# Row scores of the attention's second half inside preparation step 2, outputs of the first half in steps 0 and 1

### Which function is being tuned?

```python
def attend(q_blk):
    s = jnp.einsum('bkgqd,bksd->bkgqs', q_blk, k_t).astype(jnp.float32) * scale
    p = jax.nn.softmax(s, axis=-1).astype(v_t.dtype)
    return jnp.einsum('bkgqs,bksd->bkgqd', p, v_t)
...
def step(S, inp):
    w_t, k_t, v_t, r_t, kk_t, akk_t = inp
    S = (S * w_t[..., None, :]
         - jnp.einsum('zbhvk,zbhk->zbhv', S, kk_t)[..., None] * akk_t[..., None, :]
         + v_t[..., :, None] * k_t[..., None, :])
    return S, jnp.einsum('zbhvk,zbhk->zbhv', S, r_t)
```

### What was edited?

The nine outputs of the first half stand in steps 0 and 1 alone, and none in step 2. Row scores 4 to 7 of the second half are issued one by one: 4 at the end of step 1, 5 and 6 inside step 2, 7 at its end. The maxima follow them on VectorE: 4 at the end of step 1, 5 before the masking of the key products and 6 before the blocks are handed to GpSimd, 7 after that. In the second half's outputs, two stand one place earlier or later.

```diff
-WOVEN = ((0, ((0, 1), (2,), ())), (0, ((3, 4), (5,), ())), (0, ((6,), (7,), (8,))),
-         (1, ((0, 1), (2,), ())), (1, ((3, 4), (5, 6), ())), (1, ((7,), (8,), ())))
+WOVEN = ((0, ((0, 1), (2, 3), (4,))), (0, ((5,), (6, 7), (8,))), (1, ((), (), ())),
+         (1, ((0, 1), (2,), (3,))), (1, ((4,), (5,), (6,))), (1, ((7,), (8,), ())))
 # Attention.vector
         def step(i):
             R.alpha_masked(dve, i)
             R.decays(dve, i + 1)
+            if i == NSTEP - 1:
+                maximum(PAIRS + 1)
             R.keys_masked(dve, i)
             if i % NSTEP == NSTEP - 1:
                 R.own_masked(dve, i)
             if i + 1 < last:
                 R.scaled_keys(dve, i + 1)
+            if i == NSTEP - 1:
+                maximum(PAIRS + 2)
+            if i == NSTEP - 2:
+                maximum(PAIRS)
...
             if i == NSTEP - 1:
                 R.blocks_turned(dve, 0)
-                for n in range(PAIRS, 2 * PAIRS):
-                    maximum(n)
+                maximum(2 * PAIRS - 1)
                 finish(0)
 # Attention.tensor
-        def scores(kv):
-            if kv:
+        def scores(kv, us=range(PAIRS)):
+            if kv and us[0] == 0:
                 pe.wait_ge(self.a_p, NP * kv)
-            for u in range(PAIRS):
+            for u in us:
...
             R.alpha_products(pe, i)
+            if i == NSTEP - 1:
+                scores(1, (1,))
             for k in ks[0]:
                 output(kv, k)
             R.key_products(pe, i, True)
             for k in ks[1]:
                 output(kv, k)
+            if i == NSTEP - 1:
+                scores(1, (2,))
             if i % NSTEP == NSTEP - 1:
                 R.own_products(pe, i)
...
             for k in ks[2]:
                 output(kv, k)
+            if i == NSTEP - 2:
+                scores(1, (0,))
             if i == NSTEP - 1:
-                scores(1)
+                scores(1, (3,))
```

### Where does the old version spend its time?

One profiled execution on the slowest core, in us unless ns is written; L12 is line 12 of the kernel. 1 busy time (PEld: TensorE's weight loads), 2 busy tenths in 40 slices (PEclk: granted clock), 3 DMA queues, 4 the chain that ended last, 5 costly groups with the idle time before them and its releaser, 6 DMA issues.

```text
span 560.2 us, 10559 instructions; the slowest of 8 cores (554.9 to 560.2 us)
## 1 busy us (share of the span) xinstructions
PE 476.4 (85%) x4314; PEld 381.9 (68%) x4314; DVE 359.0 (64%) x620; ACT 213.4 (38%) x461; POOL 217.9 (39%) x298
## 2 busy tenths in 40 slices
PE   0489999999999989769877887879897899999973
PEld 0246889999999977636545556668786777668851
DVE  2678355564838137696738779998899745274543
ACT  4444483323343113447522464454543311312211
POOL 0030147444444010000078805995598488600000
PEclk9989999999999999999966797999999999999996
DMA  8999413524233266411010111000103303003001
GB/s 238 311 291 284 159 39 90 190 99 165 81 119 131 84 223 175 143 30 30 28 29 0 30 28 29 24 9 29 30 1 109 120 2 114 2 1 115 4 1 37
DMA packets 22817, 50.80 MB, mean 91 GB/s; under 512 B 1904, under 2 KB 13680, under 8 KB 22768
## 3 DMA queue, kind: packets, MB, share of 16 engines
q1 hardware_dynamic: 22768, 50.12, 28.4%
HBM read 44.34 MB, written 5.77 MB: 89 GB/s over the span
## 4 chain that ended last, share of the span: by engine, by line
PE 26%; DVE 19%; POOL 7%; issue 4%; ACT 2%; DVEq 0%; ACTq 0%; POOLq 0%
PE PS L1596 5%; POOL XS L1182 3%; POOL TMP L1180 3%; DVE INV L1196 3%; PE PS L1605 2%; PE PS L1861 2%; PE PS L1583 2%; DVE MX L1272 2%; PE PS L1349 2%; PE PS L1328 1%; DVE INV L1278 1%; DVE PLACE L1524 1%; PE PS L929 1%; DVE RATES L954 1%; PE PS L1074 1%
## 5 line engine op out<-in xcount | busy, mean ns | idle before, releaser
L721 PE MATMUL PS<-HH,SPLIT 128*128 128x390 f32 x528 | 105.0, 328 | 1.0 <-DVE X L604 1.0
L721 PEld LDWEIGHTS PS<-HH,SPLIT 128*128 128x128 f32 x528 | 86.2, 190 | 6.4 <-issue 5.8
L1182 POOL TENSOR_TENSOR XS<-XS,TMP 128x31 f32<-128x31 f32 (+15 forms) x124 | 74.3, 599 | 9.7
L1180 POOL TENSOR_TENSOR TMP<-NT,XS 128x31 f32<-128x31 f32 (+15 forms) x124 | 69.9, 564 | 9.7
L296 POOL TENSOR_TENSOR SPLIT<-WR,SPLIT 128x1024 fp32r<-128x1024 f32 x11 | 26.6, 2419 | 104.5 <-ACT SPLIT L352 104.5
L1524 DVE TENSOR_TENSOR PLACE<-PS,RH 128x512 f32<-128x512 f32 (+1 forms) x60 | 37.1, 633 | 36.0 <-PE PS L1596 35.9
L721 PE MATMUL PS<-HL,SPLIT 128*128 128x390 f32 (+1 forms) x264 | 57.1, 325 | 0.5 <-DVE HL L576 0.5
L600 DVE SCALAR_TENSOR_TENSOR X<-PS,PRM,X 128x128 f32<-128x128 f32 x72 | 19.4, 344 | 45.7 <-ACT X L390 45.7
L1596 PE MATMUL PS<-PLACE 128*128 128x128 f32 x288 | 43.6, 293 | 2.0 <-DVE PLACE L1524 2.0
L611 DVE RECIPROCAL X<-X 128x1024 f32<-128x1024 f32 (+1 forms) x6 | 36.1, 6012 | 12.6 <-ACT X L400 12.6
L721 PEld LDWEIGHTS PS<-HL,SPLIT 128*128 128x128 f32 x264 | 43.1, 189 | 0.8 <-DVE HL L576 0.8
(11 more groups left out here) (265 smaller groups left out, 987.2 us busy)
## 6 DMA issues: line engine op xcount, KB each, us to landing
WR<-in_w_slots SPq DMA_DIRECT2D x27, 512.0 KB, 4.8
LEFT<-in_w_ada SPq DMA_DIRECT2D x24, 256.0 KB, 9.7
keys<-X SPq DMA_DIRECT2D x8, 576.0 KB, 4.6
KR<-keys SPq DMA_DIRECT2D x12, 384.0 KB, 3.6
X<-in_xt SPq DMA_DIRECT2D x8, 520.0 KB, 10.4
RSTD<-in_w_ada SPq DMA_DIRECT2D x4, 512.0 KB, 4.0
LEFT<-in_w_ada SPq DMA_DIRECT2D x4, 512.0 KB, 4.3
CS<-in_w_ada SPq DMA_DIRECT2D x4, 256.0 KB, 9.9
```

Of the source, the lines that this page charges most:

```text
L721: m = pe.matmul(PS[:, slot_banks(n) + b, 0:hi - lo], w[:, n % 2, k, :], h[:, k, lo:hi], start=(k == 0 and term == 0), stop=(k == KD - 1 an ...
L1180: link(pool.tensor_tensor(t, NT[:, j + 1:32, j].unsqueeze(2).broadcast_to((P, low, left)), XS[:, j, 0:left].unsqueeze(1).broadcast_to((P, ...
L1182: step = pool.tensor_tensor(XS[:, j + 1:32, 0:left], XS[:, j + 1:32, 0:left], t, ALU.add)
```

### How long did it take before?

| | |
|---|---|
| median of 3 runs | 564.75 us (561.69 to 580.05) |
| profiled execution, its own time | 562.01 us |
| its span, slowest of 8 cores (554.9 to 560.2) | 560.2 us |
| busy in the span: PE, DVE, ACT, POOL | 476.4, 359.0, 213.4, 217.9 us |
| chain that ended last, by engine | PE 26%, DVE 19%, POOL 7% |
| granted TensorE clock, 8 cores | 0.951 to 0.970 |

### Faster or slower?

Change in run time: +1.4%.

| | before | after |
|---|---|---|
| median | 564.92 us (4 runs, 561.69 to 580.05) | 571.85 us (4 runs, 569.56 to 573.16) |
| ratio of after to before, 95% interval | | 1.0142 (1.0103 to 1.0180) |
| profiled execution, its own time | 562.01 us | 569.56 us |
| its span, slowest core | 560.2 us (core 1) | 567.8 us (core 3) |
| chain that ended last: PE, DVE, POOL | 26%, 19%, 7% | 21%, 19%, 14% |

A forecast was written before the change was run, and what follows sets the result against it. Bound by two chains, PE with DVE and POOL's substitution: 3 us gained by steps 3 and 4 lost waiting, handover 1 to 2.5 us later, against about 1 us from PE's clock; 565.5 us expected, between 558.5 and 571.

The forecast's parts named there:

- Two chains, and a new wait at the inverses: PE with DVE step to step, and POOL's substitution; DVE, there at 327.5, would wait until about 333, losing the 3 us.
- Six us for steps 0 and 1: Steps 0 and 1, PE full: 5.5 us for moved scores and weighted sums, some 0.5 for the maximum landing there.
- The start of the substitution 9.5 us later: POOL's start: 6 us from steps 0 and 1, about 2 from row scores 5 and 6, 1.5 from a maximum.
- Row scores 5 and 6 in front of the own products: PE in step 2: these row scores now wait for maxima, delaying POOL's start by about 2 us.
- The 1.5 us for the maximum set ahead of the handover: DVE in step 2: a maximum before the blocks are handed over delays POOL's start by 1.5 us.
- A slack of 7.05 us: Between POOL's substitution ending at 323.62 and DVE taking its result at 330.67, before the change.
- Nine us gained from step 2 to the end of `finish`, and steps 3 and 4 three us sooner: One row score left alone and outputs gone from step 2 save some 9 us; steps 3 and 4 begin about 3 sooner.
- A clock that stays up better: PE's clock may stay up better once the four serial waits are gone, priced at about 1 us.

### Why was the prediction wrong?

The prediction was 565.5 us (558.5 to 571.0), no measurable change. Measured were 571.85 us, ratio 1.0142 (1.0103 to 1.0180): slower, and outside the range.

**The main cause.** VectorE hands the blocks of pair 0 to GpSimd, which inverts them in 42 to 43 us, and takes the inverses after step 4. The change lets that substitution start 10.9 us later (median of the cores, counted from the first maximum: 45.76 to 56.66), against 2.85 us of slack before (end of the substitution 88.09, inverses taken 90.94). With 0.4 us for a slightly longer substitution (42.33 to 42.74) that is 10.9 + 0.4 - 2.85 = 8.5 us, and the inverses came 8.5 us later (90.94 to 99.44). Shown both ways: with the handover alone moved forward, ahead of the own masking of step 2, the changed kernel took 565.08 us, ratio to before 0.9993 (0.9966 to 1.0020); with the handover alone moved back, the kernel before took 572.44 us, ratio 1.0126 (1.0023 to 1.0229).

**Two chains, and a new wait at the inverses: right.** The prediction said that what is gained behind step 2 would be lost in a wait for GpSimd. The wait is there, 4.16 us on most cores. That it comes near the forecast (the substitution's end at 333 us against VectorE's arrival at 327.5, some 5.5 us) is luck: the substitution ended some 11 us later than before and not 9.5, and VectorE came 4.3 us later than before and not 3 sooner.

**Six us for steps 0 and 1: right.** Step 2 began 5.5 us later (start of its masking on VectorE, from the first maximum, 33.95 to 39.42).

**The start of the substitution 9.5 us later: nearly right, one term short.** It was 10.9. Row scores 5 and 6 in front of the own products were priced at 2 us and cost 4.0 (from the start of step 2 to the masking of the own products, 6.0 before and 10.0 after); taken by themselves they cost 4.9, as with the outputs alone moved that stretch took 5.1 us. The 1.5 us for the maximum set ahead of the handover were right (from the own masking to the start of the substitution, 5.80 before and 7.25 after). With the own products ahead of row scores 6 that stretch was 5.9 us and the kernel took 568.26 us, 1.0068 of before.

**A slack of 7.05 us: the step that failed.** It was read from the slowest core alone, whose TensorE ran at a granted clock of 0.69 while the four row scores stood behind step 2 (286.7 to 304.6 us). So VectorE came late to the inverses there, and the substitution looked as if it had time. There the first and the fourth maximum started 9.29 us apart. On the seven other cores the slack was 2.06 to 4.08 us. On core 4 of the same execution they are 7.55 us apart, and VectorE comes to the inverses at 325.27:

```profile
283.92 1.22 DVE L1272 TENSOR_REDUCE MX<-PS 128x1 f32<-128x1024 f32 x1 [3.83 <-PE PS L1328]
...
291.47 1.22 DVE L1272 TENSOR_REDUCE MX<-PS 128x1 f32<-128x1024 f32 x1 [0.79 <-PE PS L1328]
...
325.27 3.83 DVE L1196 STREAM_TRANSPOSE INV<-XS 128x1024 f32<-128x1024 f32 x2
```

The substitution's last instruction on core 4, by GpSimd's timeline of the same kernel, ends 2.53 us before that:

```profile
322.25 0.49 POOL L1182 TENSOR_TENSOR XS<-XS,TMP 128x31 f32<-128x31 f32 x1
```

With the median slack of 2.85 us in place of 7.05, the prediction's own 9.5 us would have given 6.7 us of delay in place of 2.5, and a forecast near 570 us. Of the 6.0 us by which the inverses came later than forecast, 4.2 are this term, 1.4 the start of the substitution and 0.4 its length. A low clock doesn't always show as slack: core 5 had the same 0.69 from step 2 to step 3, but its step 3 ran 2.6 us shorter than on most cores (11.7 us against 14.3), and its slack was 3.39 us.

**Nine us gained from step 2 to the end of `finish`, and steps 3 and 4 three us sooner: wrong, but not what set the time.** From step 2 to step 3 the cores gained 3.2 us (31.2 to 28.05): the stretch after the own masking became 7.1 us shorter, and that ahead of it 4.0 longer. Step 3 then began 2.3 us later than before and VectorE came to the inverses 4.3 us later. With the own products first it came 3.0 us sooner than before the change, and waited 7.71 us for GpSimd all the same.

**Left out: VectorE slows down beside GpSimd.** In the changed kernel the middle of the substitution lies beside step 4, and the two-input operations of 128x384 take 0.73 to 0.94 us there (core 4). With 22 of the 31 steps of the substitution left out they take 0.55 to 0.56, step 4 on VectorE takes 8.7 us in place of 12.1, and the kernel takes 560.08 us, ratio 0.9922 (0.9892 to 0.9951). VectorE arrives 8.2 us sooner there, of which some 4 to 5 go with GpSimd's work; the rest goes with a higher granted clock in step 3 (0.86 to 1.00 against 0.62 to 0.78 on seven cores) and with what lies ahead of it. With the handover forward, step 4 falls beside the last, short instructions of the substitution and takes 9.1 us. So a late handover costs the wait and 3.0 us of slower VectorE work as well. The Trainium skill, "SBUF — State Buffer", section "Who interferes with whom", says that a VectorE instruction with two SBUF inputs contends with a GpSimd instruction that reads SBUF, and that one with at most one SBUF input and outside the two-port modes doesn't. The traces agree for all but one operation: masking from PSUM keeps its 0.94 to 0.96 us (L1082) and the two-input operations get longer, except one with a broadcast second input (L966), which stays at 0.56 us.

**A clock that stays up better: wrong.** TensorE's clock stood lower, not higher. On core 4 the granted clock from the start of step 2 to the start of step 3 was 0.94 before (268.34 to 299.00 us) and 0.70 after (275.67 to 303.72 us). The rows show core 4 from 284 to 296 us, before and then after. They don't hold the same work: before, it is the last row scores behind step 2 and the first products of step 3; after, the rest of step 2 and row score 7 (length of the stretch; busy us and count of PE, PEld, DVE, ACT, POOL; granted clock, DMA share, GB/s):

```profile
284.00:296.00 12.00, 6.13 (x30) 3.82 (x30) 9.39 (x9) 1.20 (x2) 10.51 (x20) 1.00 0.00 0
```

```profile
284.00:296.00 12.00, 9.61 (x36) 7.00 (x34) 7.12 (x12) 2.63 (x9) 2.57 (x8) 0.50 0.13 33
```

With the outputs alone moved, and no row score inside step 2, the clock from step 2 to step 3 was low too (0.59 to 0.78 over the cores), so waits for maxima inside step 2 aren't needed for it; and before the change two of the eight cores were at 0.69 and 0.70 there. What sets it stays open. It is not the cause of the loss: with the handover forward the stretch of 284 to 296 us on the same core is at 0.50 too, and the kernel is as fast as before.

### What carries over to other kernels?

Where an engine off the main chain has a long job to do, the instruction that starts it is the first thing to look for in a changed order: what is put ahead of it costs its full length as soon as the slack is gone, and one handover moved into idle time was worth here all that the change had lost (ratio 0.9993 against 1.0142). Read the slack on several cores of the execution, not on the slowest alone, as a core with a lowered clock can show more of it than the others have (here 7.05 us against 2.06 to 4.08). If the long job runs on GpSimd, ask also which VectorE work it comes to lie beside.

### What did the runs show of the hardware?

VectorE operations with two SBUF inputs (128x384, 0.55 us alone) took 0.69 to 1.03 us beside GpSimd's elementwise operations (steps 3 and 4 of the changed kernel, all cores), and one of GpSimd's took 1.17 us at 301.1 us where the two before it took 0.65 and 0.73 (before, core 4). One two-input operation of VectorE, with a broadcast column as its second input (L966), stayed at 0.56 us throughout; why is open. A `tensor_scalar` of 3 columns (L963) went from 0.17 to 0.42 us.

TensorE's granted clock fell to the lower of its two levels, 1.2 GHz (0.50 for the whole stretch of 12 us), on core 4 of the changed kernel, in a step from which matmul work had been taken away. It fell around row score 6, ahead of which TensorE had waited 2.97 us for a maximum: the four matmuls of row score 5 took 1.20 us, those of row score 6 took 2.08. Before the change, on the same core, the clock from the start of step 2 to the masking of its own products (268.34 to 274.35 us) was 1.00; after it (275.67 to 285.66 us) it was 0.74.
